# Work taken out of the chain ahead of the first expert gather, and tables made on the chip, in a layer of attention and product-key experts

## The chip, the cores and the metric

The kernel runs on all 8 cores of one Trainium2 chip. Each core owns 64 of the 512 tokens and computes their whole output; the cores do not talk to each other. A core has TensorE (PE), VectorE (DVE), ScalarE (ACT), GpSimd (POOL), SyncE (SP, which here only issues loads) and 16 DMA engines. The metric is the device time in microseconds of the slowest core.

## What is computed

One decoder layer, float32, 512 tokens of width 1024: an RMS norm and an input projection, attention in two groups of heads, an output projection with a residual, then a product-key expert stage (PEER), which sets most of the time:

```python
def peer_ffn(h, wq, keys, u, v):
    q = (h @ wq).reshape(B, T, PEER_HEADS, 2, PEER_DKEY // 2)
    s = jnp.einsum('bthcd,hcnd->bthcn', q, keys)
    s1, i1 = lax.top_k(s[..., 0, :], PEER_TOPK)      # 16 of 128 keys
    s2, i2 = lax.top_k(s[..., 1, :], PEER_TOPK)
    ...
    cs, ci = lax.top_k(cand, PEER_TOPK)              # 16 of 256 sums
    eidx = jnp.take_along_axis(cidx, ci, axis=-1)    # expert numbers
    gate = jax.nn.softmax(cs, axis=-1)
    ...
        act = jax.nn.gelu(jnp.einsum('cd,ced->ce', hc, u[ec]))
        return jnp.einsum('ce,ced->cd', gc * act, v[ec])
```

Every token has 8 heads with 16 experts each, and each expert has a row of u and a row of v, 4 KB each, stored side by side. A core so gathers 64 x 8 x 16 rows of 8 KB, 67 MB, chosen by scores that are only known once the attention is done.

## The kernel before

**Waves and tiles.** The 64 tokens of a core are two waves of 32. A wave has two groups of four heads, so that 4 heads x 32 tokens fill the 128 partitions; group `i` of the four (0 and 1 in the first wave) has 16 places, and one place of one group is a tile: 128 gathered rows, 1 MB. There are 64 tiles. Tile `n` takes these steps: POOL issues the gather of tile n (L996); DVE multiplies the u half with the token's vector and sums (`dot`, L1225); ACT applies gelu (L869); DVE makes the weight (`weights`, L1237); ACT spreads it to a 128x32 matrix (L874); PE adds the weighted v half to the output (`mix`, L665).

**Slots.** The gathered rows land in nine slots of SBUF. The first eight tiles have only four of them (`slot_of`: `4 + n % 4`), since the other slots still hold the weights of the output projection. The gather of tile 4 therefore waits until `mix(0)` is done, tile 5 for `mix(1)` and so on; tiles 8 to 11 wait for the end of the output projection of the second wave (`out_made`). The 16 places of a group come from two DVE routines: `route_first(i)` finds the best 8 (and for group 0 the single best expert first, `best_found`, with which gather 0 can go), `route_second(i)` the rest and the gate. Gather 16 needs `route_first(1)`.

**Ahead of the first gather.** All engines' streams are written out by hand and run in that order; semaphores tie them. PE does the projections with inputs split in high and low parts (L370 to L411), the sum of squares for the norm (L487), the queries (L509), the compressed keys' hidden layer (L516) and, woven in, the attention of step `n` (12 steps: 2 waves x 3 kinds x 2 groups): `scores` on PE (L424), `shift` on DVE (L1075, adds the distance and finds the minimum), `exponentials` on ACT (L752), `scale` on DVE (L1087 to L1097, three instructions), `turn` on PE (L433, a transposition), `keep_turned` on ACT (L765), `weigh` on PE (L452). The first wave's output is projected (L471), its residual added (L1322), transposed (`turn_h`, L605), multiplied with the peer query weights (`peer_queries`, L619), kept (L843), transposed (`turn_queries`, L628), kept (L849) and scored against the keys (`peer_scores`, L636). DVE's `route_first(0)` begins at L1175. Steps 6 to 11 of the attention belong to the second wave and fill in around this chain. `sum_h`, `finish_h` and POOL's `root` make the norm's factor, which scales gate and gelu; it isn't needed for choosing experts.

**Loads.** SP issues them in one order, with waits on PE's progress where a load overwrites memory that is in use: the last ones are w_out after `v_made`, `wq` 0 and 1 after `q_made`, `wq` 2 and 3 after `hid_made`. Distance tables (272 KB), an identity and other constants come from memory too.

## Time and profile before

| what | value |
|---|---|
| three runs | 314.19, 315.49 and 321.14 us, median 315.49 us |
| the profiled execution | 316.21 us, its slowest core spans 314.4 us |
| spans of the eight cores | 309.0 to 314.4 us |
| busy of 314.4 us | PE 188.0, DVE 183.1, ACT 106.6, POOL 104.1 us |
| DMA over the span | 96.92 MB, 308 GB/s |
| of it gathers (POOL's queue) | 67.12 MB in 9824 packets |

A row of a timeline is: start, duration, engine, line, operation, out<-in, count, and in brackets how long the engine had been idle and what ended that. A row of stretches gives the busy time of each engine in it, then the clock granted to TensorE (1.00 is its 2.4 GHz level and 0.50 its 1.2 GHz level, a value between them is a mean), the share of the DMA engines' time and the GB/s.

### The profile page before, as it was taken

The page shows a single profiled execution, that of the slowest core. Times are in us where ns is not written, and L with a number is a line of the kernel's source. Part 1 is how long each engine was busy: PE and PEld are TensorE (multiplying, and loading weights), DVE is VectorE, ACT ScalarE, POOL GpSimd, SP SyncE. Part 2 cuts the span into 40 slices and gives each one's busy share as a digit, 9 for nine tenths or more (in the row PEclk, how much of TensorE's full clock was granted, in tenths as well). Part 3 has the DMA queues.
Part 4 walks back from the last instruction along what each step waited for, and adds up shares of the span by engine and source line. Part 5 has one row for each costly group of instructions (what it writes and reads, how often), then busy time and mean ns, then how long its engine had stood idle before and what let it go on. Part 6 is the DMA issues. An engine that isn't in the chain of part 4 may idle for free.

```text
span 314.4 us, 4344 instructions; the slowest of 8 cores (309.0 to 314.4 us)
## 1 busy us (share of the span) xinstructions
PE 188.0 (60%) x1528; PEld 96.2 (31%) x1528; DVE 183.1 (58%) x530; ACT 106.6 (34%) x263; POOL 104.1 (33%) x99
## 2 busy tenths in 40 slices
PE   7799999999998773832960555054433333342232
PEld 7587898355545440310320110010100000000000
DVE  2658571347378944768469877975545354535540
ACT  4748072239434531111351332045121242211240
POOL 0011013415045037511441586055534442454000
PEclk9988988999999997585785555555555555555555
DMA  6999998999984999999999999999999999999970
GB/s 181 324 310 353 346 346 270 365 276 317 329 319 137 271 304 314 332 337 341 339 340 337 335 290 311 348 331 339 342 337 340 339 343 342 337 300 336 304 252 19
DMA packets 15461, 96.92 MB, mean 308 GB/s; under 512 B 1728, under 2 KB 2256, under 8 KB 6608
## 3 DMA queue, kind: packets, MB, share of 16 engines
q0 software_dynamic: 9824, 67.12, 64.4%
q1 hardware_dynamic: 5616, 29.53, 28.6%
q8 instruction: 12, 0.20, 0.3%
q14 instruction: 9, 0.07, 0.1%
HBM read 96.38 MB, written 0.26 MB: 307 GB/s over the span
## 4 chain that ended last, share of the span: by engine, by line
DMA 32%; PE 31%; DVE 21%; ACT 6%; issue 4%; POOL 3%; SPq 1%; POOLq 1%; DVEq 0%; ACTq 0%
DMA wo<-in_uv,expert 19%; DMA wo<-in_uv,tail 7%; PE ps L619 4%; DVE v_rows L1225 3%; DMA v_rows<-in_uv,expert 3%; PE ps L665 3%; DMA r<-in_xT 3%; DVE wo L1225 3%; PE ps L516 3%; PE ps L509 2%; PE ps L424 2%; ACT act_out L869 2%; PE ps L471 2%; PE ps L410 2%; PE ps L411 2%
## 5 line engine op out<-in xcount | busy, mean ns | idle before, releaser
L665 PE MATMUL ps<-v_rows,rstd_b 128*32 128x256 f32 x304 | 37.1, 576 | 61.4 <-ACT rstd_b L874 54.4
L996 POOL DMA_INDIRECT v_rows<-in_uv,expert x36 | 42.9, 1191 | 60.5 <-PE ps L665 45.1
L1225 DVE CUSTOM_DVE_ANT_0 v_rows<-v_rows,r 128x1024 f32<-128x1024 f32 x38 | 46.5, 1223 | 24.5 <-DMA v_rows<-in_uv,expert 23.7
L665 PE MATMUL ps<-wo,rstd_b 128*32 128x256 f32 x208 | 27.1, 613 | 52.0 <-ACT rstd_b L874 50.0
L869 ACT ACTIVATE act_out<-act_in,stat 128x1 f32<-128x1 f32 x64 | 18.9, 295 | 114.5 <-DVE act_in L1225 114.4
L996 POOL DMA_INDIRECT wo<-in_uv,expert x24 | 29.5, 1228 | 39.1 <-PE ps L665 35.7
L1225 DVE CUSTOM_DVE_ANT_0 wo<-wo,r 128x1024 f32<-128x1024 f32 x26 | 31.9, 1225 | 15.7 <-DMA wo<-in_uv,expert 15.1
L665 PEld LDWEIGHTS ps<-v_rows,rstd_b 128*32 128x32 f32 x304 | 7.7, 133 | 88.0 <-ACT rstd_b L874 80.3
L1237 DVE SCALAR_TENSOR_TENSOR wgt<-act_out,rgsum,gate 128x1 f32<-128x1 f32 x64 | 14.1, 220 | 29.7 <-ACT act_out L869 29.6
L665 PEld LDWEIGHTS ps<-wo,rstd_b 128*32 128x32 f32 x208 | 5.2, 138 | 73.5 <-ACT rstd_b L874 68.3
L874 ACT ACTIVATE rstd_b<-own,wgt 128x32 f32<-128x32 f32 x64 | 20.6, 321 | 21.0 <-DVE wgt L1237 21.0
L619 PE MATMUL ps<-r 128*32 128x256 f32 x256 | 16.5, 415 | 0.0
L619 PEld LDWEIGHTS ps<-r 128*32 128x32 f32 x256 | 8.7, 120 | 7.7 <-issue 3.5
L752 ACT ACTIVATE r<-r,nmin 128x512 f32<-128x512 f32 (+1 forms) x12 | 7.7, 645 | 9.2 <-DVE nmin L1075 9.2
L409 PE MATMUL ps<-v_hi,x_hi 128*128 128x256 f32 (+2 forms) x32 | 10.8, 338 | 0.0
L410 PE MATMUL ps<-v_lo,x_hi 128*128 128x256 f32 (+2 forms) x32 | 10.3, 322 | 0.0
L411 PE MATMUL ps<-v_hi,x_lo 128*128 128x256 f32 (+2 forms) x32 | 10.3, 322 | 0.0
L1075 DVE CUSTOM_DVE_ANT_0 r<-t_s,ps,nsink 128x256 f32<-128x256 f32 x4 | 1.8, 479 | 12.5 <-PE ps L424 12.5
L1250 DVE SCALAR_TENSOR_TENSOR x_lo<-r,k_raw,x_hi 128x512 fp32r<-128x512 f32 x8 | 6.6, 846 | 3.8 <-ACT x_hi L777 3.6
L963 POOL TENSOR_TENSOR r<-r,small 128x1024 f32<-128x1024 f32 x2 | 3.8, 1899 | 15.0 <-ACT r L295 15.0
L516 PE MATMUL ps<-r 128*64 128x256 f32 x64 | 8.7, 412 | 0.0
L373 PE MATMUL ps<-x_lo,k_hi 128*128 128x512 f32 (+1 forms) x24 | 8.6, 372 | 0.0
(202 smaller groups left out, 368.8 us busy)
## 6 DMA issues: line engine op xcount, KB each, us to landing
r<-in_wq SPq DMA_DIRECT2D x4, 2048.0 KB, 19.3
r<-in_w_q SPq DMA_DIRECT2D x8, 512.0 KB, 15.6
r<-in_w SPq DMA_DIRECT2D x2, 2048.0 KB, 15.5
wo<-in_w_out SPq DMA_DIRECT2D x1, 4096.0 KB, 14.4
r<-in_xT SPq DMA_DIRECT2D x8, 256.0 KB, 6.8
r<-in_w_v SPq DMA_DIRECT2D x1, 1376.0 KB, 13.9
k_raw<-in_w_k SPq DMA_DIRECT2D x2, 512.0 KB, 11.7
keys<-in_keys SPq DMA_DIRECT2D x1, 1024.0 KB, 15.4
```

The lines of the kernel that those rows point to most:

```text
L373: pe.matmul(dst, k_hi[:, n % 2, k, :], x_lo[:, k, cols], start=False, stop=False)
L409: pe.matmul(dst, x_hi[:, k, ts], v_hi[:, k, 0:width], start=(k == 0), stop=False)
L410: pe.matmul(dst, x_hi[:, k, ts], v_lo[:, k, 0:width], start=False, stop=False)
L411: mm = pe.matmul(dst, x_lo[:, k, ts], v_hi[:, k, 0:width], start=False, stop=(k == KD - 1))
L516: mm = pe.matmul(ps[kv * 2 * NB:(kv + 1) * 2 * NB, HID_BANK, 0:CMP_HID], blocks[:, kv, lp, :], w1[:, lp, kv, :], start=(lp == 0), stop=(lp ...
L619: mm = pe.matmul(ps[hh * WT:(hh + 1) * WT, PQ_BANK[wave], 0:256], hT[:, b, c * WT:(c + 1) * WT], wq[2 * i + hh // 2][:, 2 * c + b, hh % 2 ...
L665: mm = pe.matmul(ps[c * WT:(c + 1) * WT, MIX_BANK[wave], 0:QUARTER], spread[:, n % 4, :], v_part(n)[:, c * QUARTER:(c + 1) * QUARTER], sta ...
L869: act.activation(act_out[:, n:n + 1], act_in[:, n:n + 1], ACT.Gelu_apprx_tanh, scale=stat[:, col:col + 1]).then_inc(S["geluded"], 1)
L874: act.activation(spread[:, n % 4, :], diag, ACT.Copy, scale=wgt[:, n:n + 1]).then_inc(S["spread_set"], 1)
L996: pool.indirect_dma_start(rows, None, table, bass.IndirectOffsetOnAxis(ap=at, axis=0)).then_inc(got, 16)
L1225: dve.tensor_tensor_reduce(u_part(n), u_part(n), h_reps[n // (TILES // 2)], 1.0, 0.0, ALU.mult, ALU.add, act_in[:, n:n + 1]).then_inc(S["d ...
L1237: dve.scalar_tensor_tensor(out=wgt[:, cols], in0=act_out[:, cols], scalar=rgsum[:, i:i + 1], in1=gate[:, i, s:s + BATCH], op0=ALU.mult, op ...
```

## The change

It has six parts. **Squares:** ACT computes the squares of x for four of eight chunks ahead of the KS weights' split, and DVE adds them in two portions, where all came behind that split. **Scores:** of `scores(4)` and `scores(5)` on PE one half each is put ahead of `turn_h(0)` and behind `peer_scores(0, 0)`. **Second peer queries:** `peer_queries(0, 1)`, `turn_queries(0, 1)` and `peer_scores(0, 1)` move from ahead of the first tile to tiles 4, 5 and 6, with ACT's two copies. **Root:** POOL's `root` for the first wave moves behind gather 0. **DVE and ACT order:** `finish_h(0)` and `route_first(0)` go ahead of `scale(8)` and `scale(9)`; `scale(10)` goes ahead of `dot(0)`, `turn(10)` ahead of `start_mix(0)`, and `keep_turned(10)` ahead of the first tile's work on ACT. **Loads:** the distance tables, the identity and `pairsum` are made on POOL by iotas and comparisons instead of loaded; one of two equal halves of a 512 KB weight is no longer loaded; the second half of the peer keys (512 KB) is loaded last; `gains` comes behind `wq` 1; w_q comes in four pieces instead of eight. The bytes fall by about 0.68 MB of 96.92.

```diff
...
             load_k(KS)
-            load(small[:, :], w["small"], small_in)
...
-            for k in range(KD):
-                load(w_q[:, k, :], w["w_q"][k], q_in[k])
+            for k in range(KD // 2):
+                load(w_q[:, 2 * k:2 * k + 2, :], w["w_q"][k].rearrange("p (a d) -> p a d", a=2), q_in[k])
...
-            load(dist_raw, w["tabs"], tabs_in)
             load(w2[:, :, :, :], w["w2"].rearrange("p (v h c) -> p v h c", v=2, h=2), w2_in)
-            load(keys[:, :, :, :], w["keys"].rearrange("p (h c n) -> p h c n", h=2 * PAIRS, c=2), keys_in)
+            load(keys[:, 0:PAIRS], w["keys"][0].rearrange("p (h c n) -> p h c n", h=PAIRS, c=2), keys_in)
             sp.wait_ge(S["v_made"], TT)
             load(wo[:, :, :], w["w_out"].rearrange("p (k c) -> p k c", k=KD), wo_in)
-            load(gains[:, :, :], w["gains"].rearrange("p (a c) -> p a c", a=2), gains_in)
             for i in range(PAIRS):
                 if i == 0:
                     sp.wait_ge(S["q_made"], 1)
                 if i == 2:
+                    load(gains[:, :, :], w["gains"].rearrange("p (a c) -> p a c", a=2), gains_in)
                     sp.wait_ge(S["hid_made"], 1)
                 load(wq[i], w["wq"][i].rearrange("p (k c) -> p k c", k=KD), wq_in[i])
+            load(keys[:, PAIRS:], w["keys"][1].rearrange("p (h c n) -> p h c n", h=PAIRS, c=2), keys_late_in)
             for i in range(WAVES):
...
-            def scores(s):
+            def scores(s, groups=(0, 1)):
                 wave, kind, width = pair_of(s)
-                if s >= 1:
-                    pe.wait_ge(S["shifted"], 2 * s)
                 if s == 3:
                     pe.wait_ge(S["qT_kept"], 2)
                     pe.wait_ge(S["c_read"], 2)
                 kT = (ksT, kwT, kswT)[kind]
-                for g in range(2):
+                for g in groups:
                     rows = slice(g * HD, (g + 1) * HD)
+                    if s >= 1:
+                        pe.wait_ge(S["shifted"], 2 * s - 1 + g)
...
-                if wave:
-                    pe.wait_ge(S["h_spread"], 4)
+                pe.wait_ge(S["h_spread"], 2 * wave + 2)
...
+            scores(4, (0,))
             turn_h(0)
-            pe.wait_ge(keys_in, 16)
-            scores(4)
+            scores(4, (1,))
             peer_queries(0, 0)
             pe.wait_ge(S["oT_kept"], 2)
             sum_h(0)
             turn_queries(0, 0)
-            scores(5)
+            scores(5, (0,))
+            pe.wait_ge(keys_in, 16)
             peer_scores(0, 0)
+            scores(5, (1,))
             send_h(0)
             turn(6)
             turn(7)
             weigh(3)
-            peer_queries(0, 1)
             turn(8)
             turn(9)
-            turn_queries(0, 1)
-            peer_scores(0, 1)
             weigh(4)
+            turn(10)
             start_mix(0)
-            turn(10)
             for n in range(TILES):
                 mix(n)
                 if n == 0:
...
...
+                if n == 4:
+                    peer_queries(0, 1)
                 if n == 5:
                     turn_h(1)
+                    turn_queries(0, 1)
                 if n == 6:
                     peer_queries(1, 0)
+                    peer_scores(0, 1)
...
+            for k in range(KD // 2):
+                square(k)
             split_k(KS)
-            for k in range(KD):
+            for k in range(KD // 2, KD):
                 square(k)
...
-            keep_queries(1)
             keep_turned(8)
             keep_turned(9)
-            keep_queries_turned(1)
+            keep_turned(10)
             for n in range(TILES):
                 tile(n)
                 if n == 0:
-                    keep_turned(10)
                     keep_turned(11)
                 if n == 1:
                     act.wait_ge(S["attended"], 2)
                     keep_out(act, 1, SWA_PS[1], PAIRS)
                     keep_out(act, 1, NSA_PS[1], 0)
+                if n == 5:
+                    keep_queries(1)
+                if n == 6:
+                    keep_queries_turned(1)
                 if n == 7:
...
+            pool.iota(place, [[0, 1]], base=0, channel_multiplier=1, allow_small_or_imprecise_dtypes=True).then_inc(S["places_set"], 1)
+            pool.iota(ident, [[1, P]], base=0, channel_multiplier=0, allow_small_or_imprecise_dtypes=True).then_inc(S["places_set"], 1)
+            pool.iota(pairsum, [[0, 4], [1, WT]], base=0, channel_multiplier=0, allow_small_or_imprecise_dtypes=True).then_inc(S["places_set"], 1)
+            pool.iota(iota, [[1, TOPK]], base=0, channel_multiplier=0, allow_small_or_imprecise_dtypes=True).then_inc(S["places_set"], 1)
+            pool.wait_ge(S["places_set"], 4)
+            pool.tensor_scalar(ident, ident, place, None, ALU.is_equal).then_inc(S["ident_set"], 1)
...
+            pool.wait_ge(S["projected"], 5)
+            pool.iota(dist_raw[:, 0:SEQ], [[-1, SEQ]], base=0, channel_multiplier=0,
+                      allow_small_or_imprecise_dtypes=True).then_inc(S["wrapped"], 1)
+            pool.iota(dist_raw[:, SEQ:], [[-CMP_STRIDE, NB]], base=1 - CMP_LEN, channel_multiplier=0,
+                      allow_small_or_imprecise_dtypes=True).then_inc(S["wrapped"], 1)
+            pool.wait_ge(S["wrapped"], 2)
+            pool.tensor_scalar(beyond[:, 0:SEQ], dist_raw[:, 0:SEQ], wrap[:, 0:1], MASKED, ALU.is_gt, ALU.mult).then_inc(S["wrapped"], 1)
+            pool.tensor_scalar(beyond[:, SEQ:], dist_raw[:, SEQ:], wrap[:, 1:2], MASKED, ALU.is_gt, ALU.mult).then_inc(S["wrapped"], 1)
+            pool.wait_ge(S["wrapped"], 4)
+            pool.tensor_tensor(dist_raw, dist_raw, beyond, ALU.add).then_inc(S["wrapped"], 1)
             for kv in range(2):
...
-            root(S["h_mean"], H_COL[0] + 1, S["h_rstd"])
...
+                if n == 1:
+                    root(S["h_mean"], H_COL[0] + 1, S["h_rstd"])
...
+            def add_squares(first, end):
+                for k in range(first, end):
+                    dve.wait_ge(S["squared"], k + 1)
+                    if k > 1:
+                        dve.wait_ge(S["squares_added"], k - 1)
+                    dve.tensor_tensor(square_sum, squares[:, 0, :] if k == 1 else square_sum, squares[:, k % 2, :],
+                                      ALU.add).then_inc(S["squares_added"], 1)
+
+            add_squares(1, KD // 2)
             split_low(KS)
-            for k in range(1, KD):
-                dve.wait_ge(S["squared"], k + 1)
-                if k > 1:
-                    dve.wait_ge(S["squares_added"], k - 1)
-                dve.tensor_tensor(square_sum, squares[:, 0, :] if k == 1 else square_sum, squares[:, k % 2, :],
-                                  ALU.add).then_inc(S["squares_added"], 1)
...
             scale(6)
             scale(7)
+            finish_h(0)
+            route_first(0)
             scale(8)
             scale(9)
-            finish_h(0)
-            route_first(0)
             shift(10)
             shift(11)
             route_second(0)
+            scale(10)
             dve.wait_ge(S["h_spread"], 2)
             for n in range(TILES):
                 if n == TILES // 2:
                     dve.wait_ge(S["h_spread"], 4)
                 dot(n)
-                if n == 0:
-                    scale(10)
                 if n == 5:
                     add_residual(1)
                     square_h(1)
```

In these rows of the order `r,nmin` with `t_n` is `shift`, the three rows with `rsum` are `scale`, `act_in` is `dot`, `wgt` is `weights`, `expert` ends `route_first` or `route_second`. On DVE, at the end of `route_first(0)`, before:

```order
L1154 SCALAR_TENSOR_TENSOR expert<-picked 128x7
L1075 ISA r,nmin<-t_n,ps 128x512
L1075 ISA nmin 128x1
L1075 ISA r,nmin<-t_n,ps 128x512
L1075 ISA nmin 128x1
L1200 MATCH_REPLACE r<-top,ps 128x128 x2
```

and of the change:

```order
L1192 SCALAR_TENSOR_TENSOR expert<-picked 128x7
L1127 TENSOR_SCALAR rsum<-sums 128x1
L1129 RECIPROCAL rsum<-rsum 128x1
L1135 TENSOR_SCALAR r<-r,rsum,gsig 128x512
L1127 TENSOR_SCALAR rsum<-sums 128x1
L1129 RECIPROCAL rsum<-rsum 128x1
L1135 TENSOR_SCALAR r<-r,rsum,gsig 128x512
L1113 ISA r,nmin<-t_n,ps 128x512
```

Two scales, which stood ahead of the routing, now stand inside it. On DVE, where the first tile begins, before:

```order
L1154 SCALAR_TENSOR_TENSOR expert<-picked 128x8
L1225 ISA v_rows,act_in<-v_rows,r 128x1024
L1225 ISA act_in 128x1
L1089 TENSOR_SCALAR rsum<-sums 128x1
L1091 RECIPROCAL rsum<-rsum 128x1
L1097 TENSOR_SCALAR r<-r,rsum,gsig 128x512
L1233 RECIPROCAL rgsum<-gsum 128x1
L1237 SCALAR_TENSOR_TENSOR wgt<-act_out,rgsum,gate 128x1
```

and of the change:

```order
L1192 SCALAR_TENSOR_TENSOR expert<-picked 128x8
L1127 TENSOR_SCALAR rsum<-sums 128x1
L1129 RECIPROCAL rsum<-rsum 128x1
L1135 TENSOR_SCALAR r<-r,rsum,gsig 128x512
L1263 ISA v_rows,act_in<-v_rows,r 128x1024
L1263 ISA act_in 128x1
L1271 RECIPROCAL rgsum<-gsum 128x1
L1275 SCALAR_TENSOR_TENSOR wgt<-act_out,rgsum,gate 128x1
```

The third scale stood between the dot and the weight and now stands ahead of the dot. On ACT, around the first tile (`v_rows<-ps` is `keep_turned`), before:

```order
L752 ACTIVATE r,sums<-r,nmin 128x512 x2
L843 COPY q_rows<-ps 128x256
L765 COPY v_rows<-ps 128x512 x2
L849 COPY q_peer<-ps 128x256
L861 ACTIVATE gate,gsum<-gate,stat 128x16
L869 ACT_TABLE_LOAD
L869 ACTIVATE act_out<-act_in,stat 128x1
```

and of the change:

```order
L766 ACTIVATE r,sums<-r,nmin 128x512 x2
L779 COPY v_rows<-ps 128x512 x3
L878 ACTIVATE gate,gsum<-gate,stat 128x16
L886 ACT_TABLE_LOAD
L886 ACTIVATE act_out<-act_in,stat 128x1
```

The two copies for the second peer queries are gone from here, and a third `keep_turned` stands ahead of the gate and of the load of gelu's table.

## Rows read from the trace of the kernel before

**Rows 1.** Stretches of the slowest core (core 0): engines, PEclk, DMA share, GB/s

```profile
53.00:93.00 40.00, 39.15 (x355) 19.95 (x353) 21.09 (x73) 18.80 (x53) 11.90 (x16) 0.95 0.97 320
93.00:98.00 5.00, 4.54 (x29) 2.00 (x28) 3.33 (x18) 1.81 (x5) 2.51 (x3) 0.88 0.18 51
113.00:114.00 1.00, 1.00 (x25) 0.70 (x21) 0.22 (x1) 0.41 (x2) 0.91 (x1) 1.00 0.54 180
120.00:300.00 180.00, 73.90 (x624) 19.77 (x624) 111.59 (x330) 47.04 (x135) 75.08 (x62) 0.55 0.99 331
```

**Rows 2.** Timeline of POOL: gathers 0, 4, 5 and 25

```profile
97.22 0.95 POOL L996 DMA_INDIRECT v_rows<-in_uv,expert  x1 [1.47 <-DVE expert L1184]
...
109.81 1.45 POOL L996 DMA_INDIRECT v_rows<-in_uv,expert  x1 [7.20 <-PE ps L665]
113.09 0.95 POOL L996 DMA_INDIRECT v_rows<-in_uv,expert  x1 [1.84 <-PE ps L665]
...
176.17 1.89 POOL L996 DMA_INDIRECT v_rows<-in_uv,expert  x1 [10.23 <-PE ps L665]
```

**Rows 3.** Timeline around the sum of squares: last low projection, then L487

```profile
27.31 0.43 PE L374 MATMUL ps<-x_hi,k_lo 128*128 128x512 f32 x1
...
28.13 1.20 PE L487 MATMUL ps<-ones,r 128*128 128x1 f32 x8 [0.38 <-DVE r L1264]
```

**Rows 4.** Chain that ended last: start, us, what; scores(4), scores(5), start of routing

```profile
87.41 1.06 PE ps L424 x4
...
93.04 1.27 PE ps L424 x4
...
95.05 0.51 DVE top L1175 x2
```

**Rows 5.** Timeline of DVE: scale(8), begin of scale(9), dot(0), then scale(10)

```profile
91.80 0.15 DVE L1089 TENSOR_SCALAR rsum<-sums 128x1 f32<-128x1 f32 x1
...
92.64 0.15 DVE L1089 TENSOR_SCALAR rsum<-sums 128x1 f32<-128x1 f32 x1
...
106.05 1.23 DVE L1225 CUSTOM_DVE_ANT_0 v_rows<-v_rows,r 128x1024 f32<-128x1024 f32 x1
...
107.58 0.55 DVE L1097 TENSOR_SCALAR r<-r,rsum,gsig 128x512 f32<-128x512 f32 x1
```

**Rows 6.** Timeline: gate, table, gelu(0), turn(10), weight, spread(0), mix(0), keep_turned(10)

```profile
104.43 0.33 ACT L861 ACTIVATE gate<-gate,stat 128x16 f32<-128x16 f32 x1
...
104.87 1.28 ACT L869 ACT_TABLE_LOAD   x1
...
107.31 0.29 ACT L869 ACTIVATE act_out<-act_in,stat 128x1 f32<-128x1 f32 x1 [1.16 <-DVE act_in L1225]
...
108.18 0.66 PE L433 MATMUL ps<-small,r 128*128 128x128 f32 x4 [1.28 <-DVE r L1097]
108.24 0.22 DVE L1237 SCALAR_TENSOR_TENSOR wgt<-act_out,rgsum,gate 128x1 f32<-128x1 f32 x1
...
108.49 0.32 ACT L874 ACTIVATE rstd_b<-own,wgt 128x32 f32<-128x32 f32 x1 [0.88 <-DVE wgt L1237]
...
108.86 0.64 PE L665 MATMUL ps<-v_rows,rstd_b 128*32 128x256 f32 x8
108.87 0.59 ACT L765 COPY v_rows<-ps 128x512 f32<-128x512 f32 x1
```

**Rows 7.** Chain that ended last: an earlier load of ACT's table, and what follows

```profile
74.65 1.28 ACT L752
75.94 0.81 ACT r L752 x2
```

**Rows 8.** Timeline of PE: mix(4), eight records as mix(0) has

```profile
124.64 1.08 PE L665 MATMUL ps<-v_rows,rstd_b 128*32 128x256 f32 x8 [3.42 <-ACT rstd_b L874]
```

**Rows 9.** Stretches of core 0 around the clock's fall and its return

```profile
122.00:123.00 1.00, 0.00 (x0) 0.00 (x0) 0.94 (x1) 0.00 (x0) 0.94 (x1) 0.60 1.10 303
132.00:133.00 1.00, 1.00 (x20) 0.54 (x16) 1.00 (x1) 0.20 (x1) 0.00 (x0) 0.78 1.14 303
```

More of the change, by code:

```diff
@@ L64 @@
 RAW_SLOT = {KC: 0, VC: 1, KS: 2, KW: 1, KSW: 0}
-SMALL = {"ident": P, "gain2T": KD, "pe": 2 * LP}
-OWNC = {"xo": HALF, "pairsum": P, "slope_n": 2, "slope_s": 2, "sink": 2, "diag": WT, "iota": TOPK}
+OWNC = {"xo": HALF, "gain2T": KD, "pe": 2 * LP, "slope_n": 2, "slope_s": 2, "sink": 2, "row": 1, "wrap": 2,
+        "nearest": WAVES, "future": WAVES, "window": WAVES}
 TABS = {"t_nsa": SEQ, "t_cmp": NB, "t_swa": SWA_KEYS}
@@ L156, in program @@
     cand = part(r4, 2 * D + 512, TOPK * TOPK)
-    small_at, n_small = columns(SMALL)
     own_at, n_own = columns(OWNC)
     tabs_at, n_tabs = columns(TABS)
-    small, own = sb("small", [P, n_small]), sb("own", [P, n_own])
-    ident = small[:, small_at["ident"]]
-    gain2T = small[:, small_at["gain2T"]]
-    pe_sb = small[:, small_at["pe"]].rearrange("p (v l) -> p v l", v=2)
+    own = sb("own", [P, n_own])
+    ident, pairsum = sb("ident", [P, P])[:, :], sb("pairsum", [P, P])[:, :]
+    place, iota = sb("place", [P, 1])[:, :], sb("iota", [P, TOPK])[:, :]
+    gain2T = own[:, own_at["gain2T"]]
+    pe_sb = own[:, own_at["pe"]].rearrange("p (v l) -> p v l", v=2)
+    row, wrap, nearest, future, window = (own[:, own_at[n]] for n in ("row", "wrap", "nearest", "future", "window"))
     h2 = xo = own[:, own_at["xo"]].rearrange("p (w c) -> p w c", w=WAVES)
-    pairsum, sink = (own[:, own_at[n]] for n in ("pairsum", "sink"))
+    sink = own[:, own_at["sink"]]
     ones = sb("ones", [P, P])[:, :]
     slope_n, slope_s = own[:, own_at["slope_n"]], own[:, own_at["slope_s"]]
-    diag, iota = own[:, own_at["diag"]], own[:, own_at["iota"]]
+    diag = pairsum[:, 0:WT]
     w2 = sb("w2", [P, 2, 2, HD])
@@ L311, in load_k @@
             def load_k(n):
-                load(k_raw[RAW_SLOT[n]], w["w_k"][n].rearrange("p (k c) -> p k c", k=KD), k_in[n])
+                if n == KSW:
+                    load(ksw_raw, w["w_ksw"].rearrange("p (k c) -> p k c", k=KD), k_in[n])
+                else:
+                    load(k_raw[RAW_SLOT[n]], w["w_k"][n].rearrange("p (k c) -> p k c", k=KD), k_in[n])
             def load_half(n, a, done):
@@ L739, in split_k @@
                     act.wait_ge(S["projected"], n - 1)
-                act.copy(k_hi[:, n % 2], k_raw[RAW_SLOT[n]]).then_inc(S["k_high"], 1)
+                if n == KSW:
+                    act.copy(halved(k_hi[:, n % 2]), ksw_twice).then_inc(S["k_high"], 1)
+                else:
+                    act.copy(k_hi[:, n % 2], k_raw[RAW_SLOT[n]]).then_inc(S["k_high"], 1)
             def square(k):
```

73 lines of the change are left out of this document (40 added, 33 removed).

## Prediction

> **What bounds the kernel now.** I read first the stretches of the slowest core, then POOL's timeline, then the chain that ended last, then the timelines of the engines around the first tile.
>
> From 120 to 300 us the DMA engines are busy 0.99 of the time at 331 GB/s, while PE has 73.9 and DVE 111.6 of 180 us [rows 1]. So the long part of the run is the stream of gathers: whatever moves the point from which this stream never breaks off moves the end by as much. A tile is 128 x 8 KB = 1.049 MB, at 331 GB/s 3.2 us.
>
> Ahead of it, from 53 to 93 us, PE is busy 39.15 of 40 us [rows 1]. The loads are nearly all hidden there (DMA 0.97), but PE isn't waiting for them; its own work sets when the scores are ready. From 93 to 98 us the DMA engines are nearly idle, 0.18 [rows 1]: the loads are done and the first gather, which begins at 97.22 on POOL after DVE's first expert [rows 2], has brought nothing yet. One would think that each microsecond by which gather 0 comes earlier is gained.
>
> The third stretch is what the reader should stop at. At 113 us, in the middle of the stream, the DMA share falls to 0.54 for one microsecond [rows 1]. Only four tiles can be under way at first. Gather 4 waits for mix(0) and is issued at 109.81, which is 12.6 us after gather 0 [rows 2]. Four tiles take at least 4 x 3.2 = 12.7 us, so it comes just as the engines run dry. **The stream is tied to mix(0), not to gather 0.** What makes mix(0) later, relative to routing, makes a hole. So I measure everything from R, the start of `route_first(0)` on DVE at 95.05 [rows 4], to gather 4: 109.81 - 95.05 = 14.76 us.
>
> **What comes ahead of R.** Squares: PE waits 0.38 us for DVE's last addition before L487 [rows 3]. With half of the squares ahead of the split ACT and DVE are done some 3 us before, by my count of their instructions, so 0.38 is gained, as PE has no other pause worth naming up to 93. Scores: a half of `scores(4)`, 1.06 / 2 = 0.53 us, fills PE's wait for the residual instead of standing behind `turn_h`; a half of `scores(5)`, 1.27 / 2 = 0.64 us, goes behind the peer scores [rows 4]. R comes 0.38 + 0.53 + 0.64 = 1.55 us earlier, at 93.50. `finish_h` and `root` are short and off this chain, so I give them nothing; gather 0 may gain some tenths more because POOL's warm-up gather no longer stands right before it. The waits on the tables are off PE's path too: the added iotas and comparisons (five on 544 columns) fall behind the last key projection, in a stretch where POOL has nothing else until the blocks are ready, and I take 0. No row of before has an iota; the nearest, a POOL operation on a few hundred columns, are of the order of 1 us each, so at worst they delay the tables by some us, and the first `shift` waits for `scores(0)` on PE.
>
> Fewer bytes: 0.68 MB at 331 GB/s are 2.1 us, and the keys' second half moves 1.6 us of load into the hole. Both only count if PE waits for a load, and 39.15 of 40 us says it doesn't. I take 0; the bound is that R comes up to 2 us earlier.
>
> **What comes between R and gather 4.** Step by step:
> - Until `dot(0)` DVE took 106.05 - 95.05 = 11.00 us [rows 4, 5]. Now `scale(8)`, `scale(9)` and `scale(10)` are in this stretch. One takes 92.64 - 91.80 = 0.84 us [rows 5]. The first two were hidden ahead of R, while DVE waited for the scores; the third ran under gelu(0). So `dot(0)` and the end of `scale(10)` are at R + 13.52.
> - Before, ACT loaded gelu's table at 104.87, under the second routing, more than a microsecond before it was needed [rows 6]. Now `keep_turned(10)` stands ahead of gate and table on ACT, and it waits for `turn(10)` on PE, which waits for `scale(10)`. All of it is in a line: turn 0.66, keep 0.59, gate and its sum 104.87 - 104.43 = 0.44, table 1.28, gelu 0.29, which is 3.26, and about 0.15 for five hand-overs of 0.03. Gelu(0) is done at R + 16.93, and `dot(0)`, 1.2 us, is hidden by it.
> - Weight and spread: 108.86 - 108.24 = 0.62 us to the start of mix, then 109.81 - 108.86 = 0.95 to gather 4 [rows 2, 6]. Gather 4 is at R + 18.50, where it was at R + 14.76: 3.74 us later.
>
> With the clock as before gather 4 so comes at 93.50 + 18.50 = 112.00 instead of 109.81: **2.2 us later**, although gather 0 is at least 1.5 us earlier.
>
> A table load costs 1.28 us on this ACT, and the exponential behind it starts at once, at 75.94 [rows 7]; that is the value in the sum. By the Trainium skill ("ScalarE: Activation LUTs", What ACT_TABLE_LOAD costs) a switch costs about 1.28 us and a drain of 1.38 us more; by that the time would be 1.4 us longer, and this trace disagrees, as it shows no such pause.
>
> **The clock.** PE did `peer_queries(0, 1)`, 32 matmuls, in this stretch, and loses it. From the last `weigh` (by my count near R + 10) PE waits for `scale(10)` until R + 13.5, and has little before that. The granted clock fell to its 1.2 GHz level within 122 to 123 us, when PE had done one mix in several microseconds, and it was back on the way to 2.4 GHz in 132 to 133, behind a long run of matmuls [rows 9]. At the lower level a mix takes 1.08 instead of 0.64 us [rows 6, 8]. I take it that the clock falls here too: mix(0) costs 0.44 more and `turn(10)` 0.66 x 0.69 = 0.45, so gather 4 is at 2.2 + 0.9 = + 3.1. Gather 5 follows gather 4 by 3.28 us [rows 2], about the time of one tile, and all but ACT's copy (0.59) of it is PE's work: turn(11), weigh(5), the compressed part and mix(1). At the lower level all the way that is 2.7 x 0.69 = 1.9 us more, and if the clock is back at once, nothing. I take 1.1 between them.
>
> Sum: 3.1 + 1.1 = **4.2 us**. The profiled execution took 316.21 us, so it would take 320.4; against the median of the three runs, 315.49, it is 319.7. I say 319.6.
>
> What moves later costs nothing in my sum: the second peer queries at tile 4 delay mix(5) to mix(7), while five tiles in the other slots have been issued, 16 us of stream.
>
> **The rivals.**
> - The clock stays at 2.4 GHz: 315.5 + 2.2 = 317.7. For it: it was 1.00 throughout 113 to 114 [rows 1]. Against it: PE has lost its filler. 0.13.
> - `keep_turned(10)` holds up nothing, because ACT reaches gate and table while DVE still routes: then only the scales count, gather 4 at + 0.3 to 0.6, 316.0. The order of ACT's rows speaks against it. 0.06.
> - The other side: the stream is bound by gather 0 after all, since four tiles last until gather 4 even so. Then 1.55 us and a few tenths for POOL are gained: 313.8. It decides if gather 4 follows gather 0 by less than some 12.6 us; I expect 16.5 or more. The dip at 113 speaks against it. 0.08.
> - ACT pauses behind the table load about as long again as the load's 1.28 us: 319.7 + 1.3 = 321.0. The next exponential at 75.94 [rows 7] speaks against it. 0.02.
> - The loads set the pace of PE on some cores, and the missing bytes bring 2 us besides: 319.7 - 2.0 = 317.7, or 315.5 with a full clock. PE's 39.15 of 40 us speaks against it. 0.05.
> - Slower by more than 2%: the second peer queries make group 1's routing late and push the next stages of DVE back. Gather 25 is issued at 176.17 after DVE's third routing [rows 2]; at 3.2 to 3.4 us a tile since 98 us the stream then lasts to about 182, with 2 to 3 us from issue to first bytes, so the reserve is some 3 us. If DVE comes x later than the stream, x - 3 is lost; with x = 6, 322.7. 0.08.
>
> **How the numbers follow.** The forecast (317 to 321.5, hole and lower clock) has 0.58. The range takes in the rivals but for the last and for the outer parts: 314.5 to 321.6. About 2% (6.3 us) is what a measurement of this kernel can tell from no change. Above 321.8 lie the last rival and a tenth of the forecast, 0.12; below 309.2 lies none of the cases, 0.03 for what I have not seen; the rest, 0.85, is within.
>
> **What would show it.** Right: R near 93.5 on core 0; gather 0 near 95.3; gather 4 near 113, after a gap of several us in which POOL waits for PE; the DMA share near 0 for 3 to 5 us between 109 and 115; ACT's table load behind the third `keep_turned`, just ahead of gelu(0), with ACT idle before it; PEclk 0.5 around mix(0). Wrong: no hole between tile 3 and tile 4, or R unmoved (then PE was not what set it), or holes near gather 25.

## The result and the profile after

The changed kernel took **322.82 us** (median of 10 executions, 321.08 to 323.52), the kernel before 315.83 us (10 executions beside it, 314.19 to 321.14). The ratio is **1.0219**, 95% interval 1.0187 to 1.025. So it became slower by 7.0 us, where I had said 4.2, and lies above the range of 314.5 to 321.6. The profiled execution took 325.08 us. Its cores (core 7 is the slowest, core 3 with 316.4 us the fastest):

```profile
core 0: 317.2 us, clock 0.684
...
core 7: 323.3 us, clock 0.675
```

The mean over the eight spans went from 311.8 to 318.7 us, 6.9 more, so the slowest core is no special case. I read core 0, as for the kernel before. POOL's timeline, which answers to [rows 2]: gathers 0, 4, 5, 16 and 25, each with what ended POOL's idle time:

```profile
97.15 0.94 POOL L1029 DMA_INDIRECT v_rows<-in_uv,expert  x1 [5.76 <-DVE expert L1222]
...
114.30 0.99 POOL L1029 DMA_INDIRECT v_rows<-in_uv,expert  x1 [11.74 <-PE ps L673]
119.63 1.55 POOL L1029 DMA_INDIRECT v_rows<-in_uv,expert  x1 [4.33 <-PE ps L673]
...
145.91 0.94 POOL L1029 DMA_INDIRECT v_rows<-in_uv,expert  x1 [9.34 <-DVE expert L1192]
...
182.37 1.89 POOL L1029 DMA_INDIRECT v_rows<-in_uv,expert  x1 [10.24 <-PE ps L673]
```

Gather 0 stands where it stood (97.22 before), gather 4 is 4.5 us later, gather 5 is 6.5 us later, and from there the distance stays: gather 25 is 6.2 us later. The stretches of core 0 (busy time of PE, PEld, DVE, ACT, POOL, then PEclk, DMA share, GB/s) show what the stream did meanwhile:

```profile
93.00:98.00 5.00, 5.00 (x26) 1.90 (x26) 2.75 (x17) 0.96 (x2) 0.85 (x1) 0.88 0.34 119
106.00:107.00 1.00, 0.00 (x0) 0.00 (x0) 0.91 (x3) 0.00 (x0) 0.00 (x0) 0.50 0.92 295
...
113.00:114.00 1.00, 1.00 (x9) 0.19 (x10) 1.00 (x2) 0.00 (x0) 0.00 (x0) 0.50 0.40 164
114.00:115.00 1.00, 1.00 (x4) 0.64 (x4) 0.49 (x2) 0.00 (x0) 0.70 (x1) 0.50 0.02 8
115.00:116.00 1.00, 0.33 (x5) 0.28 (x6) 0.10 (x1) 0.78 (x2) 0.29 (x1) 0.50 0.14 16
...
119.00:120.00 1.00, 1.00 (x16) 0.44 (x12) 0.98 (x2) 0.32 (x1) 0.37 (x1) 0.50 0.12 49
120.00:121.00 1.00, 1.00 (x16) 0.54 (x12) 0.64 (x4) 0.29 (x2) 1.00 (x1) 0.50 0.07 16
121.00:122.00 1.00, 1.00 (x20) 0.44 (x13) 1.00 (x1) 0.32 (x1) 0.18 (x1) 0.63 0.48 66
...
120.00:300.00 180.00, 81.56 (x774) 24.84 (x766) 109.69 (x328) 47.03 (x135) 83.60 (x65) 0.57 0.98 328
```

Two holes: the DMA share is near 0 for two microseconds ahead of gather 4's data, and once more for two ahead of gather 5's. Before there was a dip to 0.54 [rows 1]. PEclk is 0.50, the 1.2 GHz level, from 106 to 121 us. Over 120 to 300 us the stream is nearly full again (0.98, as 0.99 before). On cores 4 and 7 there is one more hole, near gather 25 (issued at 188.1 on core 7):

```profile
188.00:190.00 2.00, 1.08 (x8) 0.20 (x8) 1.64 (x5) 0.80 (x3) 1.90 (x1) 0.50 0.51 193
190.00:192.00 2.00, 1.17 (x12) 0.29 (x16) 1.64 (x4) 0.75 (x3) 1.47 (x2) 0.50 0.42 49
```

That is 2.1 us of DMA time on core 7, the slowest; the other six cores don't have it.

ACT between the second routing and spread(1), which answers to [rows 6]:

```profile
109.69 0.59 ACT L779 COPY v_rows<-ps 128x512 f32<-128x512 f32 x1 [6.08 <-PE ps L439]
110.17 0.31 ACT L878 ACTIVATE gate<-gate,stat 128x16 f32<-128x16 f32 x1
...
110.59 1.28 ACT L886 ACT_TABLE_LOAD   x1
111.88 0.30 ACT L886 ACTIVATE act_out<-act_in,stat 128x1 f32<-128x1 f32 x1
112.55 0.32 ACT L891 ACTIVATE rstd_b<-pairsum,wgt 128x32 f32<-128x32 f32 x1 [0.37 <-DVE wgt L1275]
```

ACT is idle for 6.08 us until PE has turned step 10; then come `keep_turned(10)`, gate, table and gelu(0) in a line, as the prediction had them. PE from the residual addition to the first two mixes, which answers to [rows 4, 6, 8]; L430 is `scores`:

```profile
85.94 1.12 PE L430 MATMUL ps<-ksT,qT 64*128 64x512 f32 x2
86.99 0.44 PE L611 MATMUL ps<-ident,own 128*128 128x128 f32 x2
87.36 1.12 PE L430 MATMUL ps<-ksT,qT 64*128 64x512 f32 x2
...
108.54 1.12 PE L439 MATMUL ps<-ident,r 128*128 128x128 f32 x4 [3.78 <-DVE r L1135]
109.44 1.06 PE L666 MATMUL ps<-own,ident 128*128 128x256 f32 x2
112.92 1.08 PE L673 MATMUL ps<-v_rows,rstd_b 128*32 128x256 f32 x8 [2.42 <-ACT rstd_b L891]
113.93 1.11 PE L439 MATMUL ps<-ident,r 128*128 128x128 f32 x4
115.72 1.97 PE L458 MATMUL ps<-v_rows,vals 128*64 128x128 f32 x16 [0.68 <-ACT v_rows L779]
```

The first and the third row are the two halves of `scores(4)`. Each takes 1.12 us; both together took 1.06 before [rows 4]. The last three rows are mix(0), turn(11) and weigh(5), all at the lower clock, between gathers 4 and 5. DVE's residual addition and the start of the routing:

```profile
86.08 0.42 DVE L1365 TENSOR_TENSOR own<-own,ps 128x256 f32<-128x256 f32 x1 [0.92 <-PE ps L477]
...
94.97 0.50 DVE L1213 MAX8 top<-ps 128x8 f32<-128x128 f32 x2 [2.39 <-PE ps L645]
```

So R, the start of `route_first(0)`, is at 94.97, where it was at 95.05: 8.89 us behind the addition, where it was 8.55.

**How the runs below are compared.** They were made on three chips, A, B and C, each with executions of the kernel before on the same chip. In some executions of most kernels, and in every one of the changed kernel on chip C (its ratio there is 1.0551), a pair of cores ran at a lower granted clock throughout, so I give for each kernel the median span over the undisturbed cores, those of pairs whose mean clock was above 0.672, and their number. The medians of single executions of one kernel lie up to 3 us apart, and most rows rest on four to six executions, so differences below about 1 us between rows tell nothing by themselves. The changed kernel was not run on chip A, and the kernel before was profiled in the first pair only: G4 - R is 14.76 us there on six cores and 15.45 and 15.53 on two, G5 - G4 3.28 to 3.70.

### The profile page after: what moved, and what is told of

Its sections match the earlier page's. It is cut to its first block, busy times and chain, and to the rows that moved or that the text cites. A ratio compares the mean times of both kernels' runs of the same rounds, so it can differ in the third digit from the quotient of the medians.

```text
span 323.3 us, 4351 instructions; the slowest of 8 cores (316.4 to 323.3 us)
## 1 busy us (share of the span) xinstructions
PE 194.4 (60%) x1528; PEld 99.4 (31%) x1528; DVE 186.0 (58%) x530; ACT 106.3 (33%) x263; POOL 115.4 (36%) x110
## 4 chain that ended last, share of the span: by engine, by line
PE 36%; DMA 26%; DVE 22%; ACT 7%; issue 6%; POOL 2%; another core or an unknown queue 1%; SPq 0%; POOLq 0%; DVEq 0%
DMA wo<-in_uv,expert 15%; DMA wo<-in_uv,tail 6%; DVE v_rows L1263 4%; DVE wo L1263 4%; PE ps L626 4%; PE ps L673 4%; PE ps L515 3%; DMA r<-in_xT 3%; ACT act_out L886 3%; PE ps L522 2%; PE ps L430 2%; DMA v_rows<-in_uv,expert 2%; PE ps L376 2%; PE ps L379 2%; PE ps L380 2%
## 5 line engine op out<-in xcount | busy, mean ns | idle before, releaser
L1029 POOL DMA_INDIRECT wo<-in_uv,expert x24 | 31.3, 1303 | 38.4 <-PE ps L673 34.7
L891 ACT ACTIVATE rstd_b<-pairsum,wgt 128x32 f32<-128x32 f32 x64 | 20.6, 321 | 24.1 <-DVE wgt L1275 22.6
L626 PE MATMUL ps<-r 128*32 128x256 f32 x256 | 17.4, 432 | 0.0
L439 PE MATMUL ps<-ident,r 128*128 128x128 f32 x40 | 7.7, 325 | 3.6 <-DVE r L1135 3.6
L477 PE MATMUL ps<-wo,x_own 128*32 128x256 f32 x128 | 9.6, 430 | 0.0
L388 PE MATMUL ps<-x_hi,k_hi 128*128 128x512 f32 x16 | 6.3, 469 | 5.1 <-ACT x_hi L791 5.1
L779 ACT COPY v_rows<-ps 128x512 f32<-128x512 f32 (+1 forms) x12 | 5.8, 508 | 10.0 <-PE ps L439 10.0
```

The lines of the kernel that those rows point to most:

```text
L477: mm = pe.matmul(ps[c * WT:(c + 1) * WT, OUT_BANK, 0:QUARTER], oT[:, b, wave_tokens(wave)], wo[:, b, c * QUARTER:(c + 1) * QUARTER], start ...
L626: mm = pe.matmul(ps[hh * WT:(hh + 1) * WT, PQ_BANK[2 * wave + i], 0:256], hT[:, b, c * WT:(c + 1) * WT], wq[2 * i + hh // 2][:, 2 * c + b, ...
L891: act.activation(spread[:, n % 4, :], diag, ACT.Copy, scale=wgt[:, n:n + 1]).then_inc(S["spread_set"], 1)
L1029: pool.indirect_dma_start(rows, None, table, bass.IndirectOffsetOnAxis(ap=at, axis=0)).then_inc(got, 16)
```

## Experiments

I write G4 - R for the time from the start of the routing to gather 4, and G5 - G4 for the spacing to gather 5, each over the profiled execution's undisturbed cores. The last column is against the kernel before on that chip.

| run | chip | G4 - R, us | G5 - G4, us | median span (cores) | against before |
|---|---|---|---|---|---|
| kernel before | A | | | 308.4 (56) | |
| a1_tile_order_back | A | 16.82 to 17.19 | 3.75 to 5.33 | 309.9 (32) | +1.5 |
| a2_tile_and_scales_back | A | 15.19 to 15.58 | 5.32 to 5.34 | 309.9 (22) | +1.5 |
| a3_scores_whole | A | 19.32 to 19.34 | 5.31 to 5.33 | 312.6 (26) | +4.2 |
| c1_filler | A | 19.68 to 19.76 | 3.29 | 311.1 (20) | +2.7 |
| kernel before | B | | | 311.8 (112) | |
| z_after_again | B | 19.31 to 19.33 | 5.32 to 5.34 | 316.7 (32) | +4.9 |
| a4_second_queries_back | B | 18.41 to 18.97 | 4.76 to 5.34 | 316.1 (30) | +4.3 |
| b1_only_order | B | 18.42 to 19.50 | 4.87 to 5.34 | 317.2 (26) | +5.4 |
| d1_parts_kept | B | 14.76 to 16.95 | 3.29 to 3.73 | 309.9 (100) | -1.9 |
| kernel before | C | | | 307.6 (168) | |
| z_after_third | C | 19.31 to 19.32 | 5.32 to 5.33 | 313.9 (18) | +6.3 |
| c2_filler_shorter | C | 18.74 to 20.18 | 3.29 to 5.35 | 311.6 (30) | +4.0 |
| b2_only_scores | C | 14.75 to 16.17 | 3.28 to 3.29 | 308.2 (76) | +0.6 |
| d2_queries_between | C | 14.74 to 15.57 | 3.66 to 5.96 | 306.3 (86) | -1.3 |

**The changed kernel again, on chips B and C.**

> The changed kernel once more, as the anchor for the runs beside it on the same chip. Gather 4 should stand 19.33 us behind the start of the routing and gather 5 another 5.33 us behind, on every core; the time about 1.02 times that of the kernel before.

> The changed kernel once more, as the anchor for the runs beside it. Gathers 4 and 5 at 19.33 and 24.66 us behind the start of the routing; 4 to 7 us above the kernel before.

The two distances are the same to 0.03 us on every chip. The ratio on chip B is 1.0123, interval 1.0046 to 1.02; on chip C the cores' median is 6.3 us higher. The loss is 4.9 to 7.0 us by chip; what may make it differ is said below.

**The order alone, put into the kernel before** (run b1_only_order). PE and ACT change likewise (`turn(10)` ahead of `start_mix(0)`, `keep_turned(10)` ahead of the first tile); on DVE:

```diff
-            scale(8)
-            scale(9)
             finish_h(0)
             route_first(0)
+            scale(8)
+            scale(9)
             ...
             route_second(0)
+            scale(10)
```

> The kernel before with nothing changed but the order around the first tile: scale(8), scale(9) behind route_first(0), scale(10) ahead of dot(0), turn(10) ahead of start_mix(0), keep_turned(10) ahead of gate(0). The second peer queries stay where they were. My working gives gather 4 at 18.5 us behind the start of the routing (14.76 in the kernel before) if the clock stays up, and the time 3 to 4 us above the kernel before; with the lower clock 4.5 to 6. Rival (the stream doesn't hang on mix(0)): no change.

POOL's gathers 0, 4 and 5 on core 1:

```profile
94.97 0.95 POOL L996 DMA_INDIRECT v_rows<-in_uv,expert  x1 [2.36 <-DVE expert L1184]
...
111.22 1.45 POOL L996 DMA_INDIRECT v_rows<-in_uv,expert  x1 [10.86 <-PE ps L665]
116.20 1.57 POOL L996 DMA_INDIRECT v_rows<-in_uv,expert  x1 [3.53 <-PE ps L665]
```

With R at 92.80, gather 4 comes 18.42 us behind it: the working was 18.50. **This order alone costs 5.4 us**, as much as the whole change on that chip (4.9). Gather 5 tells the same: it comes 23.94 us behind R in the mean over the cores, 18.28 in the first profile of the kernel before. The clock fell here too, although the second peer queries stood where they were. With the runs below the parts add up roughly, by the cores' medians: 5.4 for the order, 1.9 less for the parts kept, 0.6 for the halves, 0.6 for the second queries are 4.7, against 4.9; the two 0.6 are no more than the scatter.

**The order undone in the changed kernel**, in two steps. On PE and ACT it is the edit below, and DVE's `scale(10)` goes behind dot(0) (a1_tile_order_back); then `scale(8)` and `scale(9)` go ahead of `finish_h(0)` too (a2_tile_and_scales_back).

```diff
-            turn(10)
             start_mix(0)
+            turn(10)
             ...
-            keep_turned(10)
             for n in range(TILES):
                 tile(n)
                 if n == 0:
+                    keep_turned(10)
```

> The changed kernel, with scale(10), keep_turned(10) and turn(10) back behind the first tile's dots, gate and spread. Theory (the hole ahead of gather 4 is made by the line scale(10), turn(10), keep_turned(10), gate, table, gelu): ACT loads gelu's table under the routing again, so gather 4 comes about 17 us behind the start of route_first(0) instead of 19.33, and the time falls by about 2 us, to about 321. Rival (the second peer queries at the later tiles are what costs): the time stays within 0.5 us of the changed kernel's 322.8.

> As the run before, with scale(8) and scale(9) ahead of finish_h(0) and route_first(0) on DVE too, as in the kernel before. Theory: 1.68 us less between the start of the routing and dot(0), so gather 4 comes 15 to 15.5 us behind it (14.76 in the kernel before, plus 0.44 for a mix at the lower clock), and the hole ahead of gather 4 is nearly gone; what is left above the kernel before is the spacing of gathers 4 and 5 at the lower clock. Time about 318.5 to 319.5. If the hole isn't what costs, the time stays near 322.8.

Gather 4 moved as expected, 17.18 and 15.57 us on most cores. With the first step the time is 1.5 us above the kernel before; a3_scores_whole, which keeps the changed order and differs from the changed kernel in the halves alone, is 4.2 above it on the same chip. So the step gives about 2.7 us, more than the 2 expected, perhaps as three cores had only 3.75 us between gathers 4 and 5.

The second step moved the gathers 1.0 us further (mean G5 - R 20.84 after 21.83) and brought no time: this expectation missed. Here gather 16 didn't move. It waits for group 1's routing and comes up to 29.87 us behind gather 5 (25.06 to 26.64 in the kernel before), and in the mean 48.0 us behind R, as in a1_tile_order_back (47.8). Gather 25 follows 36.2 to 37.5 us behind it, and on cores 4, 5 and 7 the DMA share falls there (0.15 from 180 to 182 us on core 7). The end is never less than 132.9 us behind gather 25 on any undisturbed core of these profiles and is 133.5 to 134.1 behind it on five of the six here, so I take it that the end hangs on gather 16. No run tried that by itself.

**Second peer queries back ahead of the first tile** (a4_second_queries_back): these queries and ACT's two copies for them where the kernel before had them; `turn(10)` stays ahead of `start_mix(0)`.

```diff
             weigh(3)
+            peer_queries(0, 1)
             turn(8)
             turn(9)
+            turn_queries(0, 1)
+            peer_scores(0, 1)
             weigh(4)
```

> The changed kernel with peer_queries(0, 1), turn_queries(0, 1), peer_scores(0, 1) and ACT's copies for them back ahead of the first tile. Theory: they fill PE while DVE routes and keep the granted clock up, so gather 4 comes 18.5 us behind the start of the routing (19.33 now) and gather 5 follows by 3.3 to 3.7 us (5.33 now), and the routing of group 1 has nothing extra ahead of it: gather 16 comes 25 to 26.6 us behind gather 5 on every core (up to 30 now on some). Together 2.8 us less on the cores without the late routing and up to 6 us less on the slowest: time 3 to 5 us below the changed kernel. Rival (the line through scale(10) and gelu's table is all that costs): the time falls by less than 1 us.

The routing of group 1 is cured: gather 16 is 24.55 to 26.42 us behind gather 5 on every core, where z_after_again has up to 28.88. But the time fell by 0.6 us only, where 3 to 5 were expected. The queries didn't keep the clock: PE's stretches on core 5 (PE, PEclk, DMA share, GB/s), and mix(0) there:

```profile
106.00:108.00 2.00, 1.28 (x6) 0.81 0.98 266
108.00:110.00 2.00, 0.00 (x0) 0.81 1.04 324
110.00:112.00 2.00, 1.87 (x12) 0.59 0.53 209
112.00:114.00 2.00, 1.32 (x13) 0.50 0.01 4
```

```profile
110.13 0.83 PE L672 MATMUL ps<-v_rows,rstd_b 128*32 128x256 f32 x8 [2.75 <-ACT rstd_b L889]
```

With the queries in place the wait for `scale(10)` ahead of `turn(10)` is short, 1.08 us, where it is 3.78 in the changed kernel. What is left is the wait ahead of mix(0) for the first tile's spread, which hangs on ACT's copy, gate, table and gelu. Behind it PE is at the lower level when the work between gathers 4 and 5 comes. In b1_only_order it is the same: 1.25 us and 2.83 us on core 1, and 0.50 from 112 us on. The queries ahead of the waits don't prevent the fall behind them.

**Extra matmuls while PE waits** (c1_filler: four ahead of `turn(10)`, two behind `start_mix(0)`; c2_filler_shorter: three and one).

```diff
             weigh(4)
+            pe.wait_ge(S["shifted"], STEPS)
+            for _ in range(4):
+                pe.matmul(bank(7), ident, kwT[:, :], start=True, stop=True)
             turn(10)
```

> The changed kernel with extra matmuls on PE, whose results nobody reads: four of 128 x 512 behind weigh(4), while PE waits for scale(10), and two behind the first mix. Theory (the lower clock makes part of the hole and the wide spacing of gathers 4 and 5): if they keep the granted clock at 2.4 GHz, gather 4 comes 18.5 us behind the start of the routing (19.33 now), gather 5 follows by 3.3 to 3.6 us (5.33 now), and the time is 2.0 to 2.7 us shorter, about 320.4. Rival (the spacing comes from the order of the work and not from the clock): gathers 4 and 5 stay where they are, 322.8. If the clock falls all the same, the fillers stand in the way and the time is up to 1 us longer.

> The changed kernel with three extra matmuls of 128 x 512 behind weigh(4) (four in the first run with fillers, where they ended 1.4 us after scale(10) and so held turn(10) up) and one behind start_mix(0); nobody reads their results. Theory (time follows gather 5, and the lower clock costs 0.85 us of gather 4 and 2.0 us of the spacing to gather 5): gather 4 at 18.4 to 18.6 us behind the start of the routing, gather 5 3.3 us later, time 2.5 to 3 us below the changed kernel beside it. Rival (the clock moves the two gathers but the end hangs on the routing of group 1): the gathers move and the time falls by less than 1 us. If three fillers don't bring the clock back, the gathers stay.

PE's stretches in c1_filler on core 7 (PE, PEclk, DMA share, GB/s), and POOL's gathers 4 and 5 on it:

```profile
100.00:102.00 2.00, 2.00 (x4) 0.50 1.05 438
102.00:104.00 2.00, 2.00 (x7) 0.93 0.99 324
104.00:106.00 2.00, 2.00 (x9) 1.00 0.41 143
...
110.00:112.00 2.00, 2.00 (x35) 1.00 0.65 156
```

```profile
108.50 1.44 POOL L1034 DMA_INDIRECT v_rows<-in_uv,expert  x1 [12.22 <-PE ps L673]
111.79 0.94 POOL L1034 DMA_INDIRECT v_rows<-in_uv,expert  x1 [1.85 <-PE ps L673]
```

With PEclk at 1.00 gather 5 follows by 3.29 us, as in the kernel before [rows 2], and on all four undisturbed cores. **The lower clock is the whole of the 2.05 us of extra spacing.** Gather 4 itself came later, not earlier (19.76): the fillers, begun at 0.50, ended 1.4 us after `scale(10)`. Gather 5 is still 1.65 us earlier (23.00 behind R, 24.65 in a3_scores_whole), and the median span is 1.5 us below that of a3_scores_whole; 2.0 to 2.7 were expected.

In c2_filler_shorter the spacing is 3.29 us on one core only and 4.4 to 5.4 on the others. The time was 2.3 us below the changed kernel on that chip, near the 2.5 to 3 expected. That is luck, as gather 5 came only 0.8 us earlier (mean G5 - R 23.83, where z_after_third has 24.64). Gather 16 was 26.1 us behind gather 5 in the mean, where it is 27.5 in z_after_third; whether that made the rest is not shown.

**Halves of the scores** (a3_scores_whole takes them out of the changed kernel, b2_only_scores puts them into the kernel before).

```diff
-            scores(4, (0,))
             turn_h(0)
-            scores(4, (1,))
+            scores(4)
```

> The changed kernel with scores(4) and scores(5) whole again, in the places they had. My prediction counted a half as half of the whole, 0.53 and 0.64 us; by that count the routing starts 1.2 us later without the split, and the time is 1.2 us longer, 324.0. The trace of the changed kernel shows each half of scores(4) taking 1.12 us, as long as the whole took before (1.06). By that theory the split gives nothing or costs some tenths: the routing starts 0.3 to 1.0 us earlier behind the residual addition without it, and the time is 321.8 to 322.6.

> The kernel before with scores(4) and scores(5) split in halves, nothing else. The prediction's count: the routing starts 1.17 us earlier behind the residual addition (7.0 to 7.5 us) and the time is up to 1.2 us shorter. Theory from the traces (a half takes as long as the whole, since the two halves run side by side on PE): the routing starts 0.2 to 0.5 us later behind the residual addition (8.6 to 8.9 us where it was 8.2 to 8.6), the time is within 1 us of the kernel before.

In a3_scores_whole PE's timeline on core 0 has the whole of `scores(4)`, four records, in the time of a half, and R comes 8.20 us behind the addition (8.62 with the halves on most cores of the chips A to C):

```profile
82.18 1.13 PE L430 MATMUL ps<-ksT,qT 64*128 64x512 f32 x4
```

In b2_only_scores R is 8.62 to 8.69 us behind on seven cores. The ratio is 1.0021, interval 0.9996 to 1.0047. So the split costs 0.4 us of R, and the sign in the prediction was wrong. What it costs in time these runs can't tell: 0.6 us in the cores' median is within the scatter, and for a3_scores_whole there is no changed kernel on its chip.

**What is worth keeping** (d1_parts_kept: all four moves undone; kept are the squares, the late root, the tables made on the chip, the smaller and later loads).

> The changed kernel with all four moves undone (first tile's order, scale(8) and scale(9), halves of scores(4) and scores(5), second peer queries); kept are the earlier squares, the later root, the tables made on the chip, the smaller and later loads. Theory: the loads and tables cost and give nothing, the squares bring 0.3 to 0.4 us, so the time is within 1 us of the kernel before, likelier below, and gather 4 comes 14.8 to 15 us behind the start of the routing. Rival (making the tables on the chip, or the later loads, cost): more than 1.5 us above the kernel before.

Ratio 0.9954, interval 0.991 to 0.9997: this version is faster than the kernel before, if only just, by 1.5 us, and by 1.9 in the cores' median. That is more than the 0.3 to 0.4 I gave the squares, although gather 4 isn't at 14.8 to 15 us behind R as expected but at up to 16.95: ACT reaches the gate only behind its copies for the second peer queries. The likely cause of the gain stands in PE's row at the sum of squares, L487, here of b2_only_scores (core 0), which has the squares of the kernel before, and in the stretches around and behind it:

```profile
27.15 1.02 PE L487 MATMUL ps<-ones,r 128*128 128x1 f32 x8 [1.50 <-DVE r L1266]
```

```profile
20.00:30.00 10.00, 8.50 (x41) 6.86 (x41) 7.68 (x11) 8.44 (x11) 1.05 (x1) 0.98 1.00 342
29.00:33.00 4.00, 4.00 (x12) 3.10 (x12) 3.56 (x2) 1.35 (x2) 0.57 (x1) 0.57 0.98 332
```

The same stretch in the first profile of the kernel before, core 0:

```profile
20.00:30.00 10.00, 9.62 (x41) 7.90 (x40) 7.37 (x10) 8.43 (x11) 0.32 (x1) 0.81 1.01 337
```

In the profiles of b1_only_order (chip B) and b2_only_scores (chip C) PE waits 1.5 us there on every core, with PEclk at 0.98 in this row; in the first profile it waited 0.38 [rows 3], at 0.81. ACT's part of the stretch takes as long in both (8.44 and 8.43 us), while PE's falls from 9.62 to 8.50: a faster PE waits longer for the same squares. And the wait costs twice: behind it the clock falls to 0.50 for about 3 us on five of the eight cores, where L487 to the residual addition takes 56.2 us; on the other three, where it stays at 1.00, it takes 54.6. In the changed kernel the wait is gone on every chip, and on B and C that way is 54.5 us on every undisturbed core.

On chip C the addition so comes 1.8 us earlier (mean over the cores 81.86 in d2_queries_between, 83.69 in b2_only_scores), on chip B 3.0 (81.84 in d1_parts_kept, 84.81 in b1_only_order). The squares were not tried by themselves, so that they and none of the other kept parts make it is read from these rows and not shown. It would also be why the change lost less on chips B and C than in the first pair.

**An attempt at more** (d2_queries_between): as d1_parts_kept, but `peer_queries(0, 1)` stands behind `turn(9)`, its turning behind the first mix and `peer_scores(0, 1)` behind the third, with ACT's copies behind the first two tiles' spreads.

```diff
             turn(8)
             turn(9)
+            peer_queries(0, 1)
             weigh(4)
             start_mix(0)
```

> A version meant to be faster: the changed kernel with the first tile's order, the scales and the whole scores of the kernel before, and the second peer queries between turn(9) and weigh(4), their copies on ACT behind the first tile's spread. PE has its filler and ACT's gate, gelu table and gelu don't wait for it. In the run that kept the parts, ACT's copy of those queries held up the gate on seven cores of eight, so that gather 4 came 15.4 to 17.0 us behind the start of the routing and 14.76 on the eighth. Theory: gather 4 at 14.8 to 15.0 us on every core, gather 5 by 3.3 us, time 0.5 to 1.5 us below that run and 1.5 to 3 us below the kernel before. Rival: the stream of gathers is bound by gather 0 there, so nothing more is gained: 1 to 1.5 us below the kernel before.

G4 - R is 14.74 to 14.91 us on four cores and 15.57 on the others. Only three cores stay at 1.00 up to gather 5 and have it by 3.66 us; the other five were at 0.50 ahead of gather 4 and take 4.12 to 5.96 us. Ratio 0.9975, interval 0.9942 to 1.0008: not told from the kernel before, and not more than d1_parts_kept gave. The 1.5 to 3 us expected didn't come.

## Why it came out so, by the prediction's steps

- **The stream is tied to mix(0)**: right. On core 0 gather 0 stayed, gathers 4 and 5 moved, and the mean span moved with gather 5: its mean over the cores is 113.35 before and 120.18 after, 6.8 us later, the spans 6.9.
- **R + 18.50 for gather 4, 19.4 with the lower clock**: right, 19.33 on every core, in the line that was forecast: scales, turn, copy, gate, table, gelu. `turn(10)` begins 13.57 us behind R, where 13.52 was the working.
- **The table load** took 1.28 us, and gelu began at once, at 111.88, 1.29 us after the load's start. By the Trainium skill ("ScalarE: Activation LUTs", What ACT_TABLE_LOAD costs) another 1.38 us would follow; this trace disagrees again.
- **R 1.55 us earlier**: this step failed, and it is the larger part of the miss. R was 0.08 us earlier on core 0 and 0.45 later in the mean over the cores. The terms "a half of `scores(4)`, 1.06 / 2" and "a half of `scores(5)`, 1.27 / 2" were wrong: a half takes 1.12 and 1.31 us, so R came 0.34 us later behind the addition instead of 1.17 earlier. That is 1.5 us. The whole operation is two matmuls on 64 rows each, and the rows show that they run side by side. The Trainium skill says so ("TensorEngine Tiling (Array Packing)", Key Properties): different tiles can execute in parallel. The trace agrees, 1.12 us for one and 1.13 for two.
- **The squares' 0.38 us**, the third term of R: the wait ahead of L487 is gone on every core, but nothing of it is left in the mean (the addition at 86.58 before and 86.66 after). L487 itself begins 0.5 us later in the mean (28.34 on core 0, 28.13 before), as PE waits longer near 9 us for the first high parts of x, 3.1 us in the mean, 2.6 before, and 5.07 on core 7. Why is open. On core 0 the addition is 0.4 us earlier, but that came behind L487: 57.74 us from there to the addition, 58.37 before.
- **1.1 us for the spacing of gathers 4 and 5**, taken between 0 and 1.9: mis-sized. It measured 2.05 (5.33 less 3.28), the whole of the upper bound and a little more, as the clock stayed at its lower level up to 121 us. That is 0.9 us more. The fillers showed that it is the clock.
- The sum with the measured terms, all as means over the cores: R is 0.45 us later (95.07 to 95.52), gather 4 is 4.39 later against R (14.94 to 19.33), gather 5 another 1.99 (3.34 to 5.33): 6.8, and the mean span is 6.9 longer.
- **Loads, tables, root: 0**: they were not tried one by one. But PE has no pause above 0.15 us between L487 and the addition on any core of the changed kernel, so no load or table held it there.
- **The sign "R unmoved (then PE was not what set it)"** came, but its reading was wrong: PE still set it, as it had no pause up to the addition.
- **The rival of the late routing** (second peer queries, a hole near gather 25): its number, 322.7, lies beside the measured 322.8 by luck. The hole was real on cores 4 and 7, about 2 us each, and so stands in the time of the slowest core. But it isn't what made the change slow: the other six cores are 5.9 us longer in the mean without it, and a4_second_queries_back took the late routing away and won 0.6 us, which is within the scatter. Where the first hole was mostly gone it seems to have set the end (a2_tile_and_scales_back). "What moves later costs nothing" holds only behind the larger loss.
- **The queries as PE's filler**: I put the fall of the clock down to their move. With them in place it fell too (b1_only_order, a4_second_queries_back), behind PE's wait ahead of mix(0) for the line through ACT.

## What to carry to other kernels

Measure a gain from the event that the long stream hangs on, here the refill of the first buffer, not from the first gather: work that is put ahead of the first result's consumer costs its full length, and a wait of some microseconds on TensorE can cost again in the lower clock of what follows. Before an operation is split to fill a gap, see from its rows whether its parts run side by side; then a part costs as much as the whole. And price a wait at the clock of the run in question: what hides behind a slow TensorE on one chip shows on another.
